# Six transfers of the base inverse issued from ScalarE's queue at fixed slots, and the third level's transposes one slot later

**Trace summary.** How to read it: one execution, slowest core, us unless ns; L and a number is a source line. 1 busy time by engine, 2 the same in 40 slices (tenths; PEclk the granted TensorE clock), 3 DMA queues, 4 the chain that set the end, 5 groups by cost and what they waited for, 6 DMA issues and landing times. The chain is left out here.

```text
span 792.4 us, 9552 instructions; the slowest of 8 cores (776.7 to 792.4 us)
## 1 busy us (share of the span) xinstructions
PE 648.9 (82%) x3402; PEld 504.2 (64%) x3402; DVE 383.3 (48%) x737; ACT 272.8 (34%) x656; POOL 237.9 (30%) x371
## 2 busy tenths in 40 slices
PE   1874699599679929988978978988978988888975
PEld 1431699467246827877877877877867877565542
DVE  1769799692122337255255255364364354344231
ACT  3733403224125433343343343443443443211110
POOL 0028192840011462512512513514414403201000
PEclk9988799899799968978978988988987978989999
DMA  8942000033639343042052042042052031346752
GB/s 243 336 145 98 0 1 1 10 51 93 200 125 281 84 99 121 7 163 57 5 163 57 4 163 57 5 163 57 5 163 57 4 110 31 91 178 209 249 205 87
DMA packets 75265, 82.77 MB, mean 104 GB/s; under 512 B 32657, under 2 KB 60177, under 8 KB 74194
## 3 DMA queue, kind: packets, MB, share of 16 engines
q1 hardware_dynamic: 74416, 81.06, 33.3%
q10 hardware_dynamic: 802, 1.10, 0.4%
HBM read 73.86 MB, written 6.85 MB: 102 GB/s over the span
## 5 line engine op out<-in xcount | busy, mean ns | idle before, releaser
L187 PE MATMUL ps<-hH,wH 128*128 128x512 f32 (+1 forms) x320 | 138.0, 431 | 1.4 <-PEq L1061 1.4
L188 PE MATMUL ps<-hL,wH 128*128 128x512 f32 (+1 forms) x320 | 125.2, 391 | 0.0
L189 PE MATMUL ps<-hH,wL 128*128 128x512 f32 (+1 forms) x320 | 125.2, 391 | 0.0
L182 POOL TENSOR_TENSOR wL<-raw,wH 128x1024 fp32r<-128x1024 f32 x27 | 65.0, 2407 | 196.0 <-ACT wH L177 195.9
L1664 ACT ACTIVATE xs<-ps,cols 128x128 f32<-128x128 f32 x56 | 20.6, 368 | 171.5 <-PE ps L1520 171.5
L189 PEld LDWEIGHTS ps<-hH,wL 128*128 128x128 f32 x320 | 65.0, 203 | 12.8
L187 PEld LDWEIGHTS ps<-hH,wH 128*128 128x128 f32 x320 | 65.0, 203 | 11.2 <-issue 2.7
L188 PEld LDWEIGHTS ps<-hL,wH 128*128 128x128 f32 x320 | 65.3, 204 | 6.5
L1871 DVE SCALAR_TENSOR_TENSOR kc<-cin_k,cw,kc 128x1024 f32<-128x1024 f32 x24 | 42.5, 1773 | 52.3 <-ACT kc L1599 52.2
L1967 DVE SCALAR_TENSOR_TENSOR state_<-state_,cols,ps 128x128 f32<-128x128 f32 x48 | 16.6, 346 | 79.9 <-PE ps L1524 79.9
L1463 PE MATMUL ps<-Y,Nm 128*128 128x64 f32 x128 | 27.5, 404 | 24.9 <-DMA Y<-turned_image 24.9
(11 more groups left out here) (369 smaller groups left out, 1357.9 us busy)
## 6 DMA issues: line engine op xcount, KB each, us to landing
raw<-in_w_dram SPq DMA_DIRECT2D x63, 512.0 KB, 7.3
xr<-in_x_dram SPq DMA_DIRECT2D x8, 512.0 KB, 12.5
wada<-in_wada_dram SPq DMA_DIRECT2D x4, 1024.0 KB, 12.4
rg<-g_scratch SPq DMA_DIRECT2D x8, 512.0 KB, 7.1
gtan<-in_wgate_dram SPq DMA_DIRECT2D x8, 512.0 KB, 6.6
system_image<-Nm SPq DMA_DIRECT2D x8, 512.0 KB, 3.2
Y<-turned_image SPq DMA_DIRECT2D x8, 512.0 KB, 5.4
X<-inverse_image SPq DMA_DIRECT2D x8, 512.0 KB, 5.6
```

Source lines behind the costliest of these rows:

```text
L182: ins = eng.tensor_tensor(lo, raw_of(t), hi.bitcast(F32), ALU.subtract)
L187: pe.matmul(dst, lh, rh, start=first, stop=False)
L188: pe.matmul(dst, lh, rl, start=False, stop=False)
L189: return pe.matmul(dst, ll, rh, start=False, stop=last)
```

**Starting point.**

- time, median of 3 runs: 799.01 us (796.72 to 803.44)
- profiled execution, its own time: 794.26 us
- span of the slowest core (core 0): 792.4 us
- spans of the eight cores: 776.7 to 792.4 us
- busy TensorE, matmul: 648.9 us (82%)
- busy VectorE: 383.3 us (48%)
- busy ScalarE: 272.8 us (34%)
- busy GpSimd: 237.9 us (30%)
- mean granted TensorE clock, core 0: 0.890 of full speed

**Computes.**

```python
def gated_delta_rule(q, k, v, g, beta):
    ...
    kk = jnp.einsum('nbhid,nbhjd->nbhij', kc, kc)
    tmat = jnp.eye(CHUNK, dtype=q.dtype) + jnp.where(strict, bc[..., :, None] * kk * decay, 0.0)
    u = lax.linalg.triangular_solve(tmat, vc * bc[..., None], left_side=True, lower=True, unit_diagonal=True)
    w = lax.linalg.triangular_solve(tmat, kc * (bc * jnp.exp(gc))[..., None], left_side=True, lower=True, unit_diagonal=True)
    ...
    def step(state, inp):
        u_i, w_i, attn_i, qd_i, kd_i, gl_i = inp
        v_new = u_i - jnp.einsum('bhcd,bhde->bhce', w_i, state)
        o = jnp.einsum('bhcd,bhde->bhce', qd_i, state) + jnp.einsum('bhij,bhje->bhie', attn_i, v_new)
        state = state * gl_i[..., None, None] + jnp.einsum('bhcd,bhce->bhde', kd_i, v_new)
        return state, o
```

**Change tried.** ScalarE instead of SyncE issues the six transfers of the base inverse. The store of the system stands at slot 16 of the head's own turn, its load at slot 18; in the next turn the turned copy stands at slot 3 (it was 5), the two stores of the inverse at slot 4, and the two loads at slot 6, ahead of the eviction of the keys' second half in that slot. Every wait of the transfers is kept, but now ScalarE's later work waits behind it and SyncE's weight loads don't. Independently, the transposes of the third level go from slot 16 to slot 17 on TensorE and on ScalarE.

```diff
-            GATE_SLOT, EVEN_SLOT, Q_SLOT, TURNED_SLOT = 2, 2, 4, 5
+            GATE_SLOT, EVEN_SLOT, Q_SLOT, TURNED_SLOT, STORE_SLOT = 2, 2, 4, 3, 16
-            LEVEL_R, LEVEL_Y, X2_SLOT = (9, 13, 17), (11, 15, 19), 16
+            LEVEL_R, LEVEL_Y, X2_SLOT = (9, 13, 17), (11, 15, 19), 17
# on SyncE: store_system, load_system, store_inverse, load_inverse and their calls go
-                                if h >= 2:
-                                    store_system(h - 2)
-                                    load_system(h - 2)
-                                    store_inverse(h - 2)
-                                    load_inverse(h - 2)
                                 load_gate(h - 1)
...
-                        if t == tile_of_turn(HEADS) + RW:
-                            store_system(HEADS - 1)
-                            load_system(HEADS - 1)
-                        elif t == tile_of_turn(HEADS) + RW + 2:
-                            store_inverse(HEADS - 1)
-                            load_inverse(HEADS - 1)
# on ScalarE: the same four functions, with act for sp
+                    def store_system(h):
+                        for g in range(NQ):
+                            act.wait_ge(a_free[g], a_no(h, ST_KK) + 1)
+                        if h:
+                            act.wait_ge(S["n_moved"], 32 * h)
+                        act.dma_start(image_rows(n_img), N_[h % 2][:, :, :]).then_inc(S["n_moved"], 16)
+
+                    def load_system(h):
+                        act.wait_ge(S["n_moved"], 32 * h + 16)
+                        if h:
+                            act.wait_ge(S["inv_step"], INV_STEPS * h)
+                        act.dma_start(sysN[:, :, :], image_blocks(n_img)).then_inc(S["n_moved"], 16)
+
+                    def store_inverse(h):
+
+                        act.wait_ge(S["inv_step"], INV_STEPS * (h + 1))
+                        act.wait_ge(S["y_moved"], 32 * h + 16)
+                        act.dma_start(image_blocks(y_img), sysY[:, :, :]).then_inc(S["y_moved"], 16)
+                        act.wait_ge(S["inv_turned"], h + 1)
+                        act.wait_ge(S["x_moved"], 32 * h + 16)
+                        act.dma_start(image_blocks(x_img), sysX[:, :, :]).then_inc(S["x_moved"], 16)
+
+                    def load_inverse(h):
+                        act.wait_ge(S["y_moved"], 32 * h + 32)
+                        if h >= 2:
+                            act.wait_ge(S["ap_full"], NT * (h - 1))
+                        act.dma_start(Y[h % 2][:, :, :], image_rows(y_img)).then_inc(S["y_moved"], 16)
+                        act.wait_ge(S["x_moved"], 32 * h + 32)
+                        if h:
+                            for g in range(NQ):
+                                act.wait_ge(y_lev[g], (NL - 1) * h)
+                        act.dma_start(X[:, :, :], image_rows(x_img)).then_inc(S["x_moved"], 16)
...
                             split_hi(act, tile_of_turn(t + 1))
+                            store_system(t)
                             evict(t, "v", 0)
                             split_hi(act, tile_of_turn(t + 1) + 1)
+                            load_system(t)
                             evict(t, "v", 1)
...
                                 if s == TURNED_SLOT:
                                     turned_inverse(b)
+                                if s == TURNED_SLOT + 1:
+                                    store_inverse(b)
+                                if s == TURNED_SLOT + 3:
+                                    load_inverse(b)
...
                                 if s == Q_EVICT:
                                     evict(t, "q", 0)
+                                if s == STORE_SLOT:
+                                    store_system(t)
+                                if s == STORE_SLOT + 2:
+                                    load_system(t)
```

**Effect.** New time over old: 1.0078, so slower.

The changed kernel takes 806.03 us, the median of 20 runs, beside 798.84 us for the kernel before. The ratio is 1.0078 with a 95% interval of 1.0044 to 1.0112, so it is slower by some 6 us, less than 1%.

A forecast was written before the change was run, and what follows sets the result against it. TensorE, busy 82% of the span, was taken to set the pace in the head turns. +8 us for the held-up eviction and -7 us for slot 17, plus a possible clock gain, were stated as about -1 us: 798 us, 780 to 815.

The forecast's parts named there:

- a loss of about 8 us: Slot 6 on ScalarE: keys' eviction some 2.2 us later, the matmul after Y about 1.2 us later; seven turns, +8 us.
- a gain of about 7 us: Third level's transposes at slot 17: work placed ahead covers about 1 us a turn of their 10.1 us wait, -7 us.
- the later load of the system costs nothing: System's load at slot 18, ahead of the base inverse: about 7 us later, fits into 13.5 us of slack, costs nothing.
- the loads of Y and X go out 2.0 and 2.9 us after the store of the columns: Slot 6 on ScalarE: store at about 458.3 us, loads at about 460.3 and 461.2 us.
- the strongest way to a slower kernel: Freed weight loads share DMA engines with the inverse's transfers: ScalarE 2 us longer in slot 6, 2 us more a turn, 814 us.
- perhaps 1 to 3 us a turn more by the clock: TensorE at the third level's transposes: if the shorter pause keeps its clock up, another 1 to 3 us a turn return.
- the first turn has no term of its own: First head's turn: the forecast sums over seven turns and states no separate size for the first.
- The rival: Slot 6: ScalarE's fixed order alone costs the time; with loads held, wait 6 us or more, 800 us or more; no chance given.

**Why the prediction was wrong.**

The prediction said: no change that counts, 798 us, from a loss of about 8 us (ScalarE waits for the stores before it evicts the keys) and a gain of about 7 us (the later transposes). Added up, these terms give +1 us and 800 us, not the -1 us that it states. The measured outcome is a ratio of 1.0078 (1.0044 to 1.0112), some 6 us slower. The two parts did oppose each other, but both were about four times as large. With the transposes moved and nothing else, the kernel took 767.1 us beside 792.9 (0.9669). With the transfers moved and the transposes left in slot 16, it took 823.2 us beside 792.3 (1.0378). That the time still came out within about 1% of the forecast is luck: errors of about 19 us in the gain and 23 us in the loss cancelled.

**The main cause.** The move of the transfers costs 31 us and eats up the 26 us that the later transposes give. When the transfers leave SyncE's list, nothing holds that queue's loads of the gate row, the decay rows and the weights any more. They go out 0.6 to 1.4 us before the store of the inverse's columns and are under way beside it. The two 64 KB stores then take 6.5 us to land instead of 2.5 and 2.7 us. Y is asked for 6.6 us after its store, and ScalarE, which waits for both stores in order, evicts the second half of the keys at 467.51 us, 10.8 us after it began the turned copy; in the kernel before it was 1.5 us. VectorE's tap and state update follow, and TensorE's wait for the state grows from 1.6 to 7.1 us a turn. With those loads held back until the stores had landed, and nothing else different from the changed kernel, the stores took 2.5 us and the kernel 769.9 us (0.9712 of the kernel before). With only the weights held back it was 4.8 us and 781 to 784 us. So the loads beside the stores cost about 3.6% of the time by these ratios (0.9712 / 1.0078 = 0.964), some 29 us. Turns 1 to 7 by themselves show 22 us of it (396.3 less 374.1 us).

The Trainium skill has a sentence on this in "DMA: Bandwidth & Descriptors", section "Issuing engines are not separate DMA queues": DMAs initiated by the scalar, sync or gpsimd engine "will ultimately run on the same 16 DMA engines and interleave with each other". The trace agrees in so far as a store on ScalarE's queue slows from 2.5 to 6.5 us when SyncE's queue is busy; whether the engines or the memory behind them are what is short, the runs don't separate.

**What stays open.** The remainder of 6 us is small against both parts, and the runs don't show whether it comes from the change at all. The two parts by themselves multiply to 1.003, and the ends of their intervals to 0.995 and 1.012. In the profiled execution turns 1 to 7 took 396.3 us against 397.9 before. The slowest core's span was 6.7 us longer only because it began its first system matrix 12.5 us later, after a stretch at a granted clock of 0.81 in a part of the program that the change doesn't touch.

**Step by step.**

- *That the later load of the system costs nothing, as the inverse has slack.* Right: in the profiled turn GpSimd was done at 453.56 us, and the turned copy began at 456.72, as soon as the chain's step ahead of it was done. The copy waited for GpSimd only in the first and the last head (8.6 and 1.9 us; in the kernel before 10.8 us, in one head).
- *That ScalarE's wait in slot 6 holds up the eviction, and through the tap the state: about 1.2 us a turn, 8 us in all.* The mechanism was right, and so was this size as long as the stores are fast. With the loads held back, turns 2 to 7 took 328.1 us, against 320.3 us where only the transposes had moved: 7.8 us for what is left of the move, with a wait for the state of 3.7 instead of 1.6 us a turn.
- *That the loads of Y and X go out 2.0 and 2.9 us after the store of the columns.* This is the step that failed. It took over the landing time of 2.5 to 2.8 us from the kernel before, where the freed loads came only later. They went out 6.6 and 7.2 us after it (store at 459.55, loads at 466.13 and 466.79). The prediction knew this danger and named it as the strongest way to a slower kernel, but as 2 us a turn and outside its sum; it was about 3.6 us a turn (349.5 less 328.1 us over six turns), and the wait for the state alone was 7.1 instead of 3.7 us. The freed loads and the stores fall into the same microseconds: the gate row is asked for as soon as VectorE has used the last one, at slot 2, and the stores stand at slot 4.
- *That slot 17 gives about 1 us a turn, 7 us in all, and perhaps 1 to 3 us a turn more by the clock.* This term was mis-sized too. The wait was sized rightly (1.49 to 0.55 us in the turn shown), but the part by the clock was left out of the sum, and it is the larger one: 3.3 of the 4.2 us that the turn shown became shorter. Slot 17 alone took the kernel from 792.9 to 767.1 us. In the kernel before the granted clock in the 10.8 us around the transposes was 0.68, a mixture of 1.2 and 2.4 GHz; with the shorter pause it was 1.00 throughout, and a matmul of 128x512 took 0.39 instead of 0.63 us.
- *That the first turn has no term of its own.* Turn 1 became 5.6 us shorter (52.4 to 46.8 us), as in every kernel with the transfers moved (46 to 47 us). In the kernel before, SyncE could issue the first head's store at 266.68 us, right behind a weight load that had to wait for its buffer, though VectorE had begun that system at 258.02. ScalarE issued it 2.25 us after VectorE had begun it. TensorE's longest wait for Y, 13.9 us in that turn, fell to 1.1 us, with 3.4 us of another wait in its place.

"TensorE: Matmul & The Clock Gate" of the Trainium skill, section "HAM oscillation — how this bites in real kernels", describes a kernel in which matmuls start at the lower clock again after each wait for data. The rows here agree: behind the pause of 1.49 us the matmuls ran at the lower clock, and 0.9 us less wait came with 4.2 us less time over the same work.

**The rival.** That ScalarE's order would be the cause by itself falls with the run that kept this order and held the loads back: it is 3.6% faster than the changed kernel. Evicting before the wait, with the loads left free, moved the wait from the state to Y (4.3 us a turn) and gave only about 1%.

**What to carry to other kernels.**

A transfer that waits in a queue also orders what stands behind it. Whoever moves it to another queue should list which transfers become free, when they will start, and which short transfer on the critical path they will then meet; if the path is hurt, a wait on the short transfer's semaphore ahead of the bulk loads can give the time back, as it did here. Even so the move showed no gain of its own: with it and the loads held the kernel took 769.9 us, without it and the transposes moved 767.1 us on the same chip. And a pause of TensorE should be priced with the matmuls that follow it: compare their durations right behind the pause with those elsewhere before calling a 1 us wait small.

**What the runs showed of the hardware.**

A 64 KB store suffered far more from company than the large loads beside it did: beside three loads of 512 KB its landing time went from 2.5 to 6.5 us. The gate row and the decay rows that went out with it landed in 3.1 and 5.5 us in the turn shown; in the kernel before, where they followed the loads of Y and X, they took 5.7 and 6.5 us.

A pause of TensorE of 1.49 us, followed by small transposes, was followed by matmuls at 0.63 us; after one of 0.55 us in the same place they stayed at 0.39 us.

In the profiled execution of the changed kernel two cores of each die (0, 1, 4 and 5) had a granted clock of 0.81 from 160 to 200 us, well ahead of the change, where the other four had 1.00 with the same program. From 60 to 230 us the means are 0.76 to 0.77 on these four and 0.89 to 0.90 on the others, and 0.88 to 0.90 on all cores of every other trace. Why is open.
